# 32 of 48 conditioning tiles: from matmuls on TensorE to fused multiply-and-sum on VectorE

### What does this kernel compute?

```python
def run_layer(x, c, pos, mixer, w_ada, b_ada, ...):
    ada = jax.nn.silu(c) @ w_ada + b_ada
    sh1, sc1, gt1, sh2, sc2, gt2 = jnp.split(ada, 6, axis=-1)
    h = modulate(rms_norm(x, g_pre_mix), sh1, sc1)
    qa, ka, va, qi, ki, wi, qb, kb, vb, ga, gb = project(h, pos, w_in)
    oa, ob = mixer(qa, ka, va, qi, ki, wi, qb, kb, vb)
    m = jax.nn.sigmoid(ga) * (oa @ w_o_a) + jax.nn.sigmoid(gb) * (ob @ w_o_b)
    x = x + gt1[:, None] * rms_norm(m @ w_out, g_post_mix)
    h = modulate(rms_norm(x, g_pre_ffn), sh2, sc2)
    f = (jax.nn.silu(h @ w_gate) * (h @ w_up)) @ w_down
    x = x + gt2[:, None] * rms_norm(f, g_post_ffn)
```

### What was edited?

The 32 later tiles leave TensorE. Their weights are laid out by output row: partition p of a tile holds the 1024 weights of one output. `silu(c)` of both groups goes through memory once and is broadcast to all partitions (`cb`). VectorE then makes one output column of a tile by one fused multiply-and-sum over 1024 elements, two for each tile (one for each group): 64 in all, 16 of them one at a time in units 20 to 35 of the attention's 40, 24 in the `wo` stage (three to a block) and 24 behind it. The matmuls, transposes and row copies of the 32 tiles go; the same bytes are loaded, 8 tiles of them earlier than before. The final use of the columns waits until all 64 are done.

```diff
 RAW_V = 7
-N_ADA0, N_ADA, QW = 16, 32, 256
-ADA_SETS = [(0, 2, 8, 10), (4, 6, 12, 14)] + [tuple(8 * v + 2 * j for j in range(4)) for v in range(2, 6)]
+N_ADA0, QW = 16, 256
+ADA_SETS = [(0, 2, 8, 10), (4, 6, 12, 14)]
+COL_SETS = (5, 2, 3, 4)
+N_EARLY, N_COLT = KC, len(COL_SETS) * KC
+U_EARLY = 21
+PER_OUT = 3
...
+        def col_slot(k):
+
+            m = k - N_EARLY
+            slot_ = (m + 3) % RAW_A
+            return slot_, m // RAW_A + (N_EARLY // 2 if slot_ < 2 else 0)
...
+            def load_col(k):
+
+                slot_, n = (k % 2, k // 2) if k < N_EARLY else col_slot(k)
+                if k >= 2:
+                    sp.wait_ge(col_used, 2 * (k - 1) if k < N_EARLY else max(2 * N_EARLY * (k < N_EARLY + RAW_A), 2 * (k - RAW_A + 1)))
+                sp.dma_start(rawa[slot_][:, :], a["w_col"][k]).then_inc(rawa_in[slot_], 16)
 
...
                 if i == 0:
+                    for k in range(3, RAW_A):
+                        load_col(N_EARLY + k)
                     sp.wait_ge(pt_used, sets_before(NU))
                     for out_sem in (vp_out, vs_out):
                         sp.wait_ge(out_sem, 16)
                     load_gates(0)
                     load_gates(1)
                 if i >= 1:
-                    load_ada(RAW_A - 4 + 2 * i)
-                    load_ada(RAW_A - 3 + 2 * i)
+                    m0, m1 = ((PER_OUT * j // 2 if j <= KC else PER_OUT * KC // 2 + 2 * (j - KC)) for j in (i - 1, i))
+                    for k in range(N_EARLY + RAW_A + m0, min(N_EARLY + RAW_A + m1, N_COLT)):
+                        load_col(k)
                     if i < KC - 1:
                         load_gates(i + 1)
 
...
                         load_keys(ROPES[r + 2])
+                elif s == ("qk", U_EARLY - 1):
+                    sp.wait_ge(c_out, 16)
+                    sp.wait_ge(qk_ready, 20)
+                    sp.dma_start(cb[:, :, :], c_row.rearrange("w p k -> w (p k)").unsqueeze(0).to_broadcast([P, 2, D]))\
+                      .then_inc(cb_in, 16)
+                    load_col(0)
+                    wait_spread(sp, ROPE_AT[("ka", 0)])
+                    load_col(1)
+                elif s[0] == "qk" and s[1] >= U_EARLY + 3 and (s[1] - U_EARLY - 3) % 2 == 0:
+                    k = 2 + (s[1] - U_EARLY - 3) // 2
+                    if k < N_EARLY:
+                        load_col(k)
             for c in range(AT[("wo", 0)] + 2 * RAW - 1, C_OUT + 10):
                 further(c)
 
...
             act.activation(cf[:, :, 0:2], ct[:, :, :], ACT.Silu).then_inc(c_silu, 1)
+            act.activation(cw[:, :, :].rearrange("p w k -> p k w"), ct[:, :, :], ACT.Silu).then_inc(c_silu, 1)
+            act.wait_ge(c_silu, 2)
+            act.dma_start(c_row.rearrange("w p k -> p w k"), cw[:, :, :]).then_inc(c_out, 16)
 
             def rows(n):
 
...
                 v.tensor_copy(oT[:, j, 0:NS], pj[tile % 2][:, 1, 0:NS]).then_inc(pj_dve, 1)
+
+            def gain_gate(n, gt):
+
+                for w in range(2):
+                    v.tensor_tensor(gg[:, n, :, w], ada[:, gt * KC:gt * KC + KC, w], gains[:, 2 * n + 1, :],
+                                    ALU.mult).then_inc(gg_ready, 1)
+
+            def column(n):
+
+                k, w = divmod(n, 2)
+                g = COL_SETS[k // KC] * KC + k % KC
+                slot_, turn = (k % 2, k // 2) if k < N_EARLY else col_slot(k)
+                if w == 0:
+                    v.wait_ge(rawa_in[slot_], 16 * (turn + 1))
+                else:
+                    v.wait_ge(col_used, n)
+                if n == 0:
+                    v.wait_ge(cb_in, 16)
+                if n >= 2:
+                    v.wait_ge(col_used, n - 1)
+                by, x = cb[:, w, :], rawa[slot_][:, :]
+                to = x if w else junk[:, :]
+                v.tensor_tensor_reduce(out=to, in0=x, in1=by, scale=1.0, scalar=bada[:, g, w:w + 1], op0=ALU.mult,
+                                       op1=ALU.add, accum_out=ada[:, g, w:w + 1]).then_inc(col_used, 1)
+                if (n + 1) % (2 * KC) == 0:
+                    v.wait_ge(col_used, n + 1)
+                    part = COL_SETS[n // (2 * KC)]
+                    if part == 5:
+                        gain_gate(1, 5)
+                    elif part == 2:
+                        gain_gate(0, 2)
+                    elif part == 4:
+                        gain_scale(1, 4 * KC)
 
             ix = 0
             for s in SCHED:
...
+                    if 0 <= u + 1 - U_EARLY < 2 * N_EARLY:
+                        column(u + 1 - U_EARLY)
                 elif s[0] == "pv":
                     u = s[1]
                     g, t, diff = unit(u)
...
-                if d == 4:
-                    ada_ends(2)
                 n = tile_of[("ob", d)]
                 ga, gb = gates[d % 2][:, 0, :], gates[d % 2][:, 1, :]
                 v.wait_ge(pj_full, full(n))
                 v.wait_ge(gate_ready, d + 1)
                 v.tensor_tensor(two(gb), pj_view(n), two(gb), ALU.mult).then_inc(pj_dve, 1)
+                for i in range(2):
+                    column(2 * N_EARLY + PER_OUT * d + i)
                 v.wait_ge(pj_full, full(n + 1))
                 v.tensor_tensor(two(ga), pj_view(n + 1), two(ga), ALU.mult).then_inc(pj_dve, 1)
                 v.wait_ge(pj_dve, taken(n + 1, "D"))
@@ -1717,8 +1760,10 @@
                     v.wait_ge(m_hi, d)
                     v.wait_ge(m_lo, d)
                 v.tensor_tensor(mt[:, :], ga, gb, ALU.add).then_inc(m_ready, 1)
-            for n in range(3, 5):
-                ada_ends(n)
+                for i in range(2, PER_OUT):
+                    column(2 * N_EARLY + PER_OUT * d + i)
+            for n in range(2 * N_EARLY + PER_OUT * KC, 2 * N_COLT):
+                column(n)
...
                 n, kc = divmod(k, KC)
-                if k < N_ADA0:
-                    pe.wait_ge(raw0_in[k % RAW0], 16 * (k // RAW0 + 1))
-                    w = raw0[:, k % RAW0, :]
-                else:
-                    i = k - N_ADA0
-                    pe.wait_ge(rawa_in[i % RAW_A], 16 * (i // RAW_A + 1))
-                    w = rawa[i % RAW_A][:, :]
-                if k == N_ADA0:
-                    pe.wait_ge(e_ready, NU)
-                    pe.wait_ge(pt_ready, sets)
-                if kc == 0 and n >= 2:
-                    pe.wait_ge(ada_sb, n - 1)
+                pe.wait_ge(raw0_in[k % RAW0], 16 * (k // RAW0 + 1))
+                w = raw0[:, k % RAW0, :]
                 for j in range(4):
                     ins = mm(lg[32 * j:32 * j + 32, n % 2, 0:QW], cf[:, kc, :], w[:, j * QW:(j + 1) * QW], start=(kc == 0),
                              stop=(kc == KC - 1))
...
             for d in range(KC):
-                if d == 4:
-                    ada_rows(2)
                 c = AT[("wo", d)]
                 for i, name in enumerate(("ob", "oa")):
-                    ada_chunk(N_ADA0 + 2 * d + i)
                     if i == 0:
                         wait_lo(pe, c)
...
             for d in range(KC - 2):
-                if d % 4 == 0:
-                    ada_rows(3 + d // 4)
                 tile = T_OUT + d
                 for kc in range(KC):
-                    if kc % (KC // 2) == 0:
-                        ada_chunk(N_ADA0 + 2 * KC + 2 * d + 2 * kc // KC)
                     if kc == 0:
                         wait_lo(pe, C_OUT + d)
                         pj_free(pe, tile)
...
                     if h == 0:
-                        for k in range(2):
-                            ada_chunk(N_ADA0 + 2 * KC + 2 * d + k)
                         wait_lo(pe, C_OUT + d)
                         pj_free(pe, T_OUT + d)
                     for kc in range(KC):
                         ins = half_blocks(C_OUT + d, T_OUT + d, kc, mh[:, kc, COLS[h]], ml[:, kc, COLS[h]], h)
-                        if h and kc == 1:
-                            if d == KC - 2:
-                                stat1(0)
-                            else:
-                                ada_rows(5)
+                        if h and kc == 1 and d == KC - 2:
+                            pe.wait_ge(col_used, 2 * N_COLT)
+                            stat1(0)
                     ins.then_inc(pj_full if h else y7_full, 1)
             stat1(1)
 
...
                        for cols in ADA_SETS for kc in range(KC)])
+    w_col = _np.stack([x["w_ada"][0][:, g * P:(g + 1) * P].T.reshape(P, KC, P).transpose(0, 2, 1).reshape(P, D)
+                       for v in COL_SETS for g in range(v * KC, (v + 1) * KC)])
     tokens = _np.concatenate([x["x_sample"][0], x["x_prompt"][0]], axis=0)
```

More of the change, by code:

```diff
@@ L286, in build @@
         ct, _ = sb("ct", [P, KC, 2])
+        cw, _ = sb("cw", [P, 2, KC])
         wis, _ = sb("wis", [P, 5, IH])
@@ L346, in build @@
         assert off_gz1 + T * 4 <= e
-        tw, n = sb("tw", [P, 2, 2, KEYS], F32R, n + T * 4)
+        off_tw = n + T * 4
+        tw, n = sb("tw", [P, 2, 2, KEYS], F32R, off_tw)
```

(38 more changed lines are left out.)

### What did one profiled run look like?

The page is one execution under the profiler, slowest core; times in us unless marked ns, Lnnn a source line. Parts: engine busy times, 40 slices in busy tenths (PEclk is TensorE's granted clock), DMA queues, the critical chain, the costliest instruction groups (busy, mean ns, idle before and its releaser), DMA issues. The chain is left out here.

```text
span 953.7 us, 17497 instructions
## 1 busy us (share of the span) xinstructions
PE 904.9 (95%) x6752; PEld 859.6 (90%) x6752; DVE 574.4 (60%) x1101; ACT 460.8 (48%) x883; POOL 335.0 (35%) x192
## 2 busy tenths in 40 slices
PE   4898999999999999999999999999999999999995
PEld 1698998899998989988888899999999999999994
DVE  4765788788885333422100899999999999100006
ACT  4765444556557555543333764544544447222221
POOL 2133016536463121144445043333333330554350
PEclk9899999999999999999999999999999999999998
DMA  9853063674562214457865202222222222222202
GB/s 366 323 159 108 8 165 104 161 194 125 141 192 72 70 47 146 151 188 272 312 207 199 89 1 89 90 89 95 109 108 89 90 76 92 91 64 89 92 31 100
DMA packets 41235, 123.90 MB, mean 130 GB/s; under 512 B 5504, under 2 KB 10624, under 8 KB 40896
## 3 DMA queue, kind: packets, MB, share of 16 engines
q1 hardware_dynamic: 36656, 114.54, 37.1%
q10 hardware_dynamic: 4496, 8.23, 2.4%
HBM read 100.38 MB, written 10.32 MB: 116 GB/s over the span
## 5 line engine op out<-in xcount | busy, mean ns | idle before, releaser
L1371 POOL TENSOR_TENSOR wlo<-raw,whi 128x1024 fp32r<-128x1024 f32 x53 | 128.5, 2427 | 271.4 <-ACT whi L935 267.0
L2026 PE MATMUL pj<-hh,whi 128*128 128x288 f32 x544 | 124.1, 310 | 3.4 <-ACT zs L1016 2.4
L2026 PE MATMUL pj<-hh,wlo 128*128 128x288 f32 x544 | 117.2, 297 | 0.0
L2026 PE MATMUL pj<-hl,whi 128*128 128x288 f32 x544 | 116.7, 296 | 0.0
L1424 POOL TENSOR_TENSOR op_lo<-ssum,op_hi 128x512 fp32r<-128x512 f32 x40 | 53.5, 1359 | 149.4 <-PE pj L2284 126.0
L2026 PEld LDWEIGHTS pj<-hh,whi 128*128 128x128 f32 x544 | 87.0, 192 | 6.1 <-issue 3.2
L2026 PEld LDWEIGHTS pj<-hh,wlo 128*128 128x128 f32 x544 | 88.1, 190 | 0.0
L2026 PEld LDWEIGHTS pj<-hl,whi 128*128 128x128 f32 x544 | 87.8, 190 | 0.0
L1259 ACT ACTIVATE op_hi<-ssum 128x512 fp32r<-128x512 f32 x80 | 50.3, 628 | 72.3 <-DVE ssum L1755 54.4
L1964 DVE RECIPROCAL rstd<-rms 128x288 f32<-128x288 f32 x2 | 3.9, 1952 | 122.0 <-ACT rms L1193 122.0
L1433 POOL TENSOR_TENSOR dlo<-rawd,dhi 128x1408 fp32r<-128x1408 f32 x14 | 47.1, 3362 | 83.7 <-ACT dhi L1319 83.7
(11 more groups left out here) (295 smaller groups left out, 2728.0 us busy)
## 6 DMA issues: line engine op xcount, KB each, us to landing
raw<-in_w_s SPq DMA_DIRECT2D x54, 512.0 KB, 4.7
sraw<-in_w_s SPq DMA_DIRECT2D x40, 512.0 KB, 4.3
rawa<-in_w_ada SPq DMA_DIRECT2D x32, 512.0 KB, 6.2
rawd<-in_w_d SPq DMA_DIRECT2D x16, 704.0 KB, 4.1
kz<-tw SPq DMA_DIRECT2D x40, 208.0 KB, 4.8
raw<-in_w_ada SPq DMA_DIRECT2D x16, 512.0 KB, 10.2
g_raw<-gz ACTq DMA_DIRECT2D x16, 288.0 KB, 2.4
gate<-g_raw SPq DMA_DIRECT2D x8, 576.0 KB, 3.8
```

Source lines behind the costliest of these rows:

```text
L1371: pool.tensor_tensor(rest, raw_of(c), whole.bitcast(F32), ALU.subtract).then_inc(w_lo, 1)
L2026: ins = mm(pj[tile % 2][:, h, 0:HALF], w[:, slot(c), b:b + P], x[:, kc, h * HALF:(h + 1) * HALF], start=(kc == first and w is whi and x is ...
```

### How fast was the old version?

| what | value |
|---|---|
| median of 3 runs | 954.65 us |
| the profiled execution, its own time | 955.55 us |
| span of that execution | 953.7 us, 17497 instructions |
| busy over the span | PE 904.9, DVE 574.4, ACT 460.8, POOL 335.0 us |
| 300 to 402 us (end of the attention): busy of 102 us | PE 96.18, DVE 40.20, POOL 20.93 |
| 402 to 440 us: busy of 38 us, DMA share | PE 38.00, DVE 13.40, POOL 17.14; 0.64 |
| 440 to 480 us: busy of 40 us, DMA share | PE 40.00, DVE 8.42, POOL 19.10; 0.80 |
| 480 to 520 us: busy of 40 us, DMA share | PE 40.00, DVE 0.42, POOL 19.32; 0.66 |
| GpSimd busy, `wo` stage (402 to 466 us) | 29.1 us: 8 `wlo` of 2.39 us, 7 `ml` of 1.43 us |
| GpSimd busy, `w_out` stage (466 to 530 us) | about 29 us: 7 `wlo`, 6 `acc` of 1.43 us, 1 `own_lo` of 2.41 us, 1 `ml` of 1.44 us |
| granted TensorE clock in all of these stretches | 1.00 |

### What was predicted before the run?

Behind the attention TensorE was taken as the bound, busy from 402 to 520 us. Its 23 us gain would be eaten by VectorE's and GpSimd's exclusive times, gate products and early columns: 957 us, range 940 to 969.

### What happened to the run time?

New time over old: 1.0119, so slower.

The kernel takes 966.3 us, the median of 4 runs (964.21 to 968.03), against 954.87 us before (4 runs). The ratio is 1.0119, with a 95% interval of 1.0094 to 1.0145: the change costs 11.4 us. The profiled execution is the fastest of the four, 964.21 us with a span of 962.4 us against 953.7 us before, so the two traces differ by only 8.7 us.

What follows compares the result with a forecast made beforehand.

Steps and rivals of the forecast that it cites:

- a few more for the gate products: VectorE's gate products from PSUM fit only in part into the engines' summed times, which adds a few microseconds.
- TensorE's relief of about 23 us: Behind the attention, 32 conditioning tiles cost TensorE about 21 us, their transposes and bank changes perhaps 2 us more.
- the forecast's own 8.0 less 1.5: TensorE's time for a `wo` block without the tiles: 8.0 us less 1.5 us, given as 6.4 us.
- A column costs 1.31 us alone: A VectorE column of 1024 elements takes about 1.23 us, 1.31 us with the read of the accumulator.
- Three columns and three gate operations fit nearly under TensorE's 6.4 us: In a `wo` block VectorE's three columns and three gate operations of 0.76 us make 6.2 us, just below TensorE's 6.4 us.
- The two engines' times add up in the `wo` stage, 69 us against 64 us: GpSimd 29 us, columns 31 us, gate sums 6 us and `otl` some 3 us: 69 us against 64 us before.
- The early columns cost 1 to 3 us: The 16 early columns, in the attention, may cost TensorE 1 to 3 us.
- The `w_out` stage takes 60 us against 64 us: In the `w_out` stage GpSimd's 29 us and the columns' 31 us add to 60 us, against 64 us before.
- The rival: Interleaved turns and ring slack let TensorE keep about 15 of 23 us: 940 us; faster by over 0.2% had chance 0.40.

### Why the prediction had the direction right and the size too small

The main cause of the 11.4 us is that the 48 late columns and GpSimd's subtractions read two operands each from SBUF and so run one after the other. With the broadcast operand moved to PSUM, and the same columns and weights, the kernel took 940.7 us instead of 966.3 us: the sharing, with the waits that it sets off, costs about 25 us, more than the change gains. With GpSimd's subtractions in the two stages cut to a sixteenth and the columns untouched it took 938.5 us, which says the same from the other side.

The forecast was 957 us, 2.3 us above the kernel before, with a chance of 0.45 for slower and 0.40 for faster. So the mechanism was foreseen, but that the sign came out owes something to luck. The forecast's own terms (5 us lost in the `wo` stage, 4 us gained in the `w_out` stage, 1 to 3 us for the early columns and a few more for the gate products) add up to some 4 to 7 us and not to 2.3 us.

- **TensorE's relief of about 23 us: right.** With all columns cut to 16 elements the trace has the last product of the `w_out` stage 23.9 us earlier (506.1 against 530.0 us), though these short columns still wait for GpSimd. A block of the `wo` stage fell from 7.9 to 6.4 us, as forecast (the forecast's own 8.0 less 1.5 is 6.5). Of these 23.9 us the kernel kept 18.7 us by the medians, 935.5 against 954.2 us in the same session. In the trace the stretch behind the stage is 4.2 us longer, and its granted clock was 0.66 from 560 to 570 us, where the kernel before had 1.00 from 530 to 900 us.
- **A column costs 1.31 us alone: right.** It took 1.28 us and 0.08 us for the accumulator wherever GpSimd was not in its way. Three columns and three gate operations fit nearly under TensorE's 6.4 us: with the broadcast in PSUM the block took 6.5 us. So VectorE's load as such was not the trouble.
- **The two engines' times add up in the `wo` stage, 69 us against 64 us: right.** A block took 8.4 us, eight of them 67 us, and the stage from the first to the last gate sum (`mt`) grew by 3.4 us.
- **The early columns cost 1 to 3 us: right**, by the traces 1.8 us up to the first gate sum, and 1.9 us by the medians of the kernels with only the late columns and with all columns cut to 16 elements, whose intervals overlap.
- **The `w_out` stage takes 60 us against 64 us: this step failed.** From the last gate sum to the last product it took 537.4 - 472.0 = 65.4 us, against 530.0 - 466.8 = 63.2 us before: 2 us lost instead of 4 us gained. The sum of the exclusive times was treated as if it were the stage's length, but the columns must be done before the stage is over. They ended at 528.4 us, 56.4 us into the stage and so even sooner than the 60 us, while TensorE needed them about one block short of its end: it stood 6.7 us for the last column, and another 9.0 us of its work came behind that. The 56.4 and the 9.0 us are the 65.4 us. Before that, TensorE had stood 5.1 us for late low parts. They were late because loads of weights stood in SyncE's order behind loads of conditioning tiles that waited for VectorE's columns, and because the subtractions themselves were held up: from 480 to 512 us ScalarE, which makes the high parts, waited 17.4 us for weights, and a subtraction took up to 3.4 instead of 2.39 us. No run changed that order of loads alone, so its share is not shown. Some of the matmuls behind these waits ran at half the clock (last section).
- **Where the traced loss lies.** The traces differ by 8.7 us: 1.8 us in the attention, 3.4 us in the `wo` stage, 2.2 us in the `w_out` stage and 1.3 us behind it. The 6 us between a gain of 4 and a loss of 2 us are most of what the forecast's 2.3 us lack of the 8.7 us. The medians differ by 2.7 us more than the traces, and the traces do not show where that went.
- **The rival, 940 us if the two engines' turns interleave and GpSimd's weight work slips into the slack of the ring of weight buffers**: that time was reached only by taking the sharing away. While the operands shared SBUF the ring's slack did not hold, as the wait for late low parts shows.

Why the turns are exclusive, and not a mere slowing, is read from ends: in the kernel after, an operation of either engine that was issued inside one of the other ended about its own lone length after it, and with the columns cut to 16 elements one that takes 0.23 us alone took 2.42 us behind a GpSimd subtraction of 2.40 us. The Trainium skill calls it an exclusive lock, in "SBUF — State Buffer", section "Who interferes with whom".

### What carries over to other kernels?

Before work is given to an engine that looks idle, look at what the operation reads: a VectorE operation with two SBUF operands costs its own time plus what GpSimd has in flight (2.42 instead of 0.23 us here, behind a subtraction of 2.40 us), and GpSimd pays the same back. Add both engines' busy times in the stage, compare the sum with the time up to the moment when the result is needed and not with the stage's end, and put one operand into a free PSUM bank where the sum is too long: here that alone turned 11.4 us lost into 13.5 us gained. Idle VectorE time in a profile is not free time for such operations while GpSimd is busy for half of it. And look at what is issued in the same order: a load that waits for the slowed engine holds back the loads behind it, here for 23.2 us of a stretch of 32 us.

### What did the runs show of the hardware that was not expected?

GpSimd is held up as well as VectorE. From 400 to 530 us its `wlo` had a mean of 2.39 us before the change; beside a stream of columns the mean was 3.11 us, and `acc`, its running sum of 128x576, went from 1.43 to 2.41 us.

TensorE's clock fell after its waits. The granted clock was 1.00 from 285 to 545 us before. The kernel after had 0.93 from 425 to 475 us, where VectorE was busy for 49.66 of the 50 us and TensorE waited for it. In its `w_out` stage it had, by stretch (us, busy us of each engine with its instructions, granted clock, DMA share, GB/s):

```profile
512.00:521.00 9.00, 6.75 (x40) 6.52 (x39) 8.93 (x7) 1.06 (x1) 9.00 (x4) 0.81 1.01 366
...
521.00:532.00 11.00, 4.31 (x15) 3.21 (x14) 7.60 (x8) 2.18 (x8) 6.30 (x3) 0.74 0.14 51
```

In the timeline of the same kernel, behind a wait of 2.25 us for a low part, the matmuls start 0.24 us apart and then, at 519.5 us, 0.13 us apart:

```profile
516.03 0.61 PE L2069 MATMUL pj<-mh,whi 128*128 128x288 f32 x1 [2.25 <-POOL wlo L1396]
...
518.35 0.44 PE L2069 MATMUL pj<-mh,whi 128*128 128x288 f32 x1
518.59 0.44 PE L2069 MATMUL pj<-ml,whi 128*128 128x288 f32 x1
...
519.88 0.29 PE L2069 MATMUL pj<-mh,wlo 128*128 128x288 f32 x1
520.01 0.29 PE L2069 MATMUL pj<-mh,whi 128*128 128x288 f32 x1
```

That is the lower of the two levels, 1.2 instead of 2.4 GHz, from 516.0 to 519.5 us. The 14 matmuls in between came 0.11 us further apart than the later ones, about 1.5 us in all as an estimate. With the broadcast in PSUM the granted clock is 1.00 in every stretch of 25 us from 400 to 550 us. So a part of the loss in the `w_out` stage is TensorE's own slowness behind the waits; it went with them, and no run priced it by itself.
